# Two tiles share one reading of the merge weights, and the projections' bf16 copies are stored later

## The chip, the cores and the metric

One Trainium2 chip, all 8 of its cores. Each core runs the same program on its own two prompt sequences and its own four sample streams, and no core waits for another. The metric is the device time of the slowest core, in microseconds.

## The reference, cut to what matters

The network has two layers. Per layer, with h = RMSNorm(x) * (1 + scale) + shift:

```python
proj = h @ w_in            # -> [u_A, v_A, z_A | q_B, f_B, i_B, z_B | g_A, g_B], 1024 columns each
y_a = gelu(u) * (tril(W_s) @ LN(gelu(v)) + b_s) * silu(z_a)
# branch B, per head: f = lb + (1-lb) sigmoid(f_B), k = 1 - f
# S_t = diag(f_t) S_{t-1} + k_t i_t^T ;  o_t = S_t^T silu(q_t)
y_b = RMSNorm_head(o) * silu(z_b)
m = sigmoid(g_a) * (y_a @ w_pa) + sigmoid(g_b) * (y_b @ w_pb)
x = x + gate * (m @ w_o)
```

After both layers a final RMSNorm follows. shift, scale and gate come from silu(c) @ w_ada + b_ada. All weights arrive in float32. Outputs are y, the state S and, for the sample streams, the normalised v.

## The kernel before

A core's 4096 prompt tokens are 8 tiles of 512 (tiles 0 to 7); its 256 sample tokens are tile 8. A **unit** is one tile through one layer. The 18 units run in the order (tile, layer) = (0,0) (1,0) (0,1) (1,1) (2,0) (3,0) (2,1) (3,1) and so on, with the samples' two units near the end (units 15 and 17, numbered from 0). Activations stay in the core's on-chip memory, weights do not fit there.

The weights of one layer are 30 **blocks** of 1024 x 512. Blocks 0 to 13 are the projections (f, i, q, z_B, v, u, z_A), 14 to 21 the merge (each holds 128 columns of w_pa, w_pb, g_A and g_B), 22 and 23 are w_o, and 24 to 29 are w_ada, used once. Every unit reads blocks 0 to 23 in order, through a ring of four buffers (`wb`, NW = 4): 440 loads in the stream, 8 of them of w_ada.

A block is read in one of two ways. Either GpSimd's queue reads the float32 block from `wall` and the DMA converts it to bf16 on the way (a **cast**, 2 MB read, 1 MB written; `casts`, L1029), or SyncE's queue reads a bf16 copy from `wsc` (a **reload**, 1 MB; L1213). The copy is written once from the buffer (`keep`, L1198, a **store**), at a use that `kept_at` chooses: here at the first to fourth use of a layer, so all of units 0 to 7 hold casts (136 in the stream) and the rest hold reloads (304). A buffer takes its next block when TensorE is done with the last one and, where it was stored, when the store has landed.

TensorE (`pe_prog`) runs a fixed list. In a unit it does the **projection stage**: f and i, q, then a list of 32 groups (`dense_order`) into which the recurrence is woven: `scores`, `update` (L500), `outputs` (L511, L513), and, in z_A, the spatial matmul (L555). Then comes the **merge stage**: eight times the two gates and the two products, then eight groups of w_o. Each group is 8 matmuls of 128x512 into one of eight PSUM banks, taken in rotation; a group waits until the bank's last reader is done.

The decayed keys `kd` and the gated outputs `y_b` must be transposed. Units 0 to 7 do that on TensorE (`kt`, L449, and `yT`, L524; VectorE copies the results out, L887, L928). From unit 8 on (`by_dma`) SyncE issues DMA transposes (L1248, L1256), 8 of each per unit.

ScalarE does the activations and writes h; VectorE the scans, masks, states and the update of x; GpSimd makes the decayed keys (L1096), three operations per head group for the rsqrt of `y_b` (L1156, L1157, L1161), one product per z_A group (L1165), and the sums of squares for the next unit's norm (L1061, L1063; `norm_sums`), which stand in its program after the projection stage. Two tiles alternate, so the next unit's x is ready during the present merge stage.

Of the kernel before, what the change touches and what calls it, by code (L numbers as in the profile page):

```python
# [14 lines left out]
NT = 9  # L15
NPT = 8
# [34 lines left out]

def shape_of(t):
    if t < NPT:
        return dict(p=True, T=512, NB=4, seq=t // 4, first=t % 4 == 0, last=t % 4 == 3, segs=[(0, 512, t // 4)])
    return dict(p=False, T=256, NB=2, seq=None, first=True, last=True, segs=[(i * 64, i * 64 + 64, 2 + i) for i in range(4)])


def weight_order():

    out = []  # L60
    for u, (t, l) in enumerate(UNITS):
        for i in range(24):
            out.append((l, i))
            if i in ADA.get(u, {}):
                la, k = ADA[u][i]
                out.append((la, B_ADA + k))
    return out

ADA = {0: {11: (0, 4), 13: (0, 5)}, 1: {6: (1, 0), 9: (1, 1), 11: (1, 2), 13: (1, 3)}, 2: {11: (1, 4), 13: (1, 5)}}
# [12 lines left out]
def use_of(u):  # L85
    return sum(l == UNITS[u][1] for _, l in UNITS[:u])


def is_cast(u, b):

    return b >= B_ADA or use_of(u) <= kept_at(b)


def is_kept(u, b):

    return b < B_ADA and use_of(u) == kept_at(b)


def by_dma(u):

    return u >= 8
# [34 lines left out]
def build_nc():  # L136
    nc = bass.Bass("TRN2", target_bir_lowering=False)
# [11 lines left out]
    identb_d = dram_in("identb", [128, 128], BF16)  # L149
# [10 lines left out]
    with ExitStack() as es:  # L160
# [11 lines left out]
        kdT = sb("kdT", [128, 4, 1024], BF16); szb = sb("szb", [128, 4, 1024], BF16)  # L172
        gu = sb("gu", [128, 8, 512], BF16); ktl = sb("ktl", [128, 8, 512], BF16)
# [7 lines left out]
        identb = sb("identb", [128, 128], BF16); onesD = sb("onesD", [128, 128])  # L181
# [6 lines left out]


# [35 lines left out]
        def x_of(u, c):  # L225

            t, l = UNITS[u]
            if t == NPT and l == 0:
                return fr[:, (0, 1, 6, 7)[c // 2], c % 2 * 256:(c % 2 + 1) * 256]
            return xT[t % 2][:, c, :shape_of(t)["T"]]  # L230
# [20 lines left out]
        t_gu = tick("gelu_u", 8); t_z = tick("silu_za", 8); t_gt = tick("gate", 16); t_rn = tick("rstd_norm", 2, first=NU)  # L251
        t_rf = tick("rstd_final", 2, first=NT); t_xs = tick("x_squared", 8); t_h = tick("h_chunk", 8, 32); t_cst = tick("act_const", 0)
        s_ia = sem("i_scalar")

        s_id = sem("i_vector")
        t_xn = tick("x_normed", 8); t_w = tick("ln_k", 8); t_sc = tick("scan", 8)
        t_ext = tick("ends", 8); t_rel = tick("rel", 8); t_qx = tick("q_rel", 16, 8); t_kt = tick("kd_tok", 8, 0, first=8)
        t_bn = tick("bn", 12, 6); t_vn = tick("v_normed", 4); t_at = tick("A_masked", 32, 16)
        t_S = tick("S_next", 32); t_yb = tick("y_b", 8, 4); t_yT = tick("y_b_feat", 8); t_s = tick("s_gate", 8)
        t_ya = tick("y_a", 8); t_mp = tick("gated", 16); t_m = tick("merged", 8); t_xu = tick("x_next", 8, 32)  # L260
        t_fy = tick("x_final", 8, first=NT); t_mod = tick("mod", 0); t_dc = tick("dve_const", 0); t_su = tick("setup", 0)

# [8 lines left out]
        d_bo = sem("d_bsp_out"); d_bs = tick("d_bsp", 1, step=16); d_sp = [sem("d_sp0"), sem("d_sp1")]  # L271
        d_kt = [tick(f"d_kd_tok{i}", 0, 4, first=8, step=16) for i in range(2)]; d_yT = sem("d_y_feat")
# [25 lines left out]
        landed, kept, in_wsc, n_p, n_w, n_st = [], {}, {}, [0] * NW, [0] * NW, [0] * NW
        for w, (l, b) in enumerate(order):
            i = w % NW  # L300
            pos[(unit_w[w], b)] = w
            if is_cast(unit_w[w], b):
# [5 lines left out]
            if is_kept(unit_w[w], b):  # L308
# [25 lines left out]
        def pe_prog(e):  # L334
# [5 lines left out]
            def bank(tag, tick_, value, hold=False):  # L340
# [3 lines left out]
                if hold:  # L344
                    held.add(i)
# [1033 lines left out]
```

## Time and profile before

| | us |
|---|---|
| median of 2 runs | 3326.18 (3324.76 to 3327.59) |
| profiled execution | 3331.79 |
| its span on the slowest core | 3330.2 |
| spans of the eight cores | 3310.3 to 3330.2 |
| TensorE busy | 3123.7 (94%) |
| VectorE, ScalarE, GpSimd busy | 2067.4, 1629.8, 1478.5 |
| share of 16 DMA engines, queue of SyncE | 40.3% |
| share of 16 DMA engines, queue of GpSimd | 27.9% |

The span is cut into 40 slices of some 83 us. TensorE has most of its idle time in the first ten, where the DMA engines are busy at nine tenths or more, and in the last five, where the sample units are.

### The profile page before, as it was taken

The page shows a single profiled execution, that of the slowest core. Times are in us where ns is not written, and L with a number is a line of the kernel's source. Part 1 is how long each engine was busy: PE and PEld are TensorE (multiplying, and loading weights), DVE is VectorE, ACT ScalarE, POOL GpSimd, SP SyncE. Part 2 cuts the span into 40 slices and gives each one's busy share as a digit, 9 for nine tenths or more (in the row PEclk, how much of TensorE's full clock was granted, in tenths as well). Part 3 has the DMA queues.
Part 4 walks back from the last instruction along what each step waited for, and adds up shares of the span by engine and source line. Part 5 has one row for each costly group of instructions (what it writes and reads, how often), then busy time and mean ns, then how long its engine had stood idle before and what let it go on. Part 6 is the DMA issues. An engine that isn't in the chain of part 4 may idle for free.

```text
span 3330.2 us, 56774 instructions; the slowest of 8 cores (3310.3 to 3330.2 us)
## 1 busy us (share of the span) xinstructions
PE 3123.7 (94%) x18137; PEld 1571.6 (47%) x18462; DVE 2067.4 (62%) x3887; ACT 1629.8 (49%) x3978; POOL 1478.5 (44%) x1685
## 2 busy tenths in 40 slices
PE   5898899898999999999999999999999999979987
PEld 2444445444454544445454545444454545455446
DVE  4746557375584747577575747474766657457656
ACT  4524446273453626364453637373645455447363
POOL 4433526355352534545262525354453515363434
PEclk9999999999999999999999999999999999999998
DMA  9999978998787667677564544555455545685477
GB/s 162 192 186 172 185 142 139 187 171 209 160 225 196 181 167 191 155 203 222 174 200 158 153 158 154 170 165 177 162 199 166 151 162 162 220 271 198 148 221 245
DMA packets 170158, 604.29 MB, mean 181 GB/s; under 512 B 92176, under 2 KB 98704, under 8 KB 104720
## 3 DMA queue, kind: packets, MB, share of 16 engines
q1 hardware_dynamic: 148272, 445.44, 40.3%
q0 software_dynamic: 21600, 155.20, 27.9%
q8 instruction: 159, 2.61, 0.3%
q14 instruction: 127, 1.04, 0.1%
HBM read 648.82 MB, written 78.64 MB: 218 GB/s over the span
## 4 chain that ended last, share of the span: by engine, by line
PE 66%; DMA 11%; ACT 6%; DVE 6%; POOL 6%; issue 5%; SPq 0%; POOLq 0%; DVEq 0%; ACTq 0%
PE pb L406 46%; PE pb L413 14%; DMA sb_wb<-wall 8%; DMA wsc<-sb_wb 2%; POOL sb_xa L1038 2%; DMA sb_wb<-wsc 1%; ACT sb_h L642 1%; PE pb L500 1%; POOL sb_fr L1115 1%; POOL sb_kd L1096 1%; PE pb L511 1%; PE pb L513 1%; DVE sb_fr L860 1%; PE pb L475 1%; ACT sb_fr L691 1%
## 5 line engine op out<-in xcount | busy, mean ns | idle before, releaser
L406 PE MATMUL pb<-sb_h,sb_wb 128*128 128x512 bf16 (+1 forms) x6743 | 1495.6, 371 | 89.4 <-DMA sb_wb<-wall 47.0
L406 PEld LDWEIGHTS pb<-sb_h,sb_wb 128*128 128x128 bf16 x6912 | 671.1, 99 | 798.0 <-issue 126.8
L413 PE MATMUL pb<-sb_wb,sb_h 128*128 128x512 bf16 x3168 | 750.0, 384 | 36.2 <-DMA sb_wb<-wall 19.8
L998 DVE SCALAR_TENSOR_TENSOR sb_fr<-sb_fr,pb 128x512 f32<-128x512 f32 (+1 forms) x288 | 189.4, 658 | 663.9 <-PE pb L406 663.9
L770 ACT ACTIVATE sb_fr<-pb 128x512 f32<-128x512 f32 (+1 forms) x288 | 164.2, 574 | 729.5 <-PE pb L406 636.8
L413 PEld LDWEIGHTS pb<-sb_wb,sb_h 128*128 128x128 bf16 x3264 | 315.5, 99 | 393.6 <-issue 52.4
L1115 POOL TENSOR_TENSOR sb_fr<-sb_fr 128x512 f32<-128x512 f32 (+1 forms) x144 | 174.1, 1209 | 542.8 <-DVE sb_fr L863 542.7
L406 PE MATMUL pb<-sb_gu,sb_wb 128*128 128x512 bf16 (+1 forms) x1138 | 259.5, 369 | 4.8 <-DVE sb_gu L986 4.0
L406 PE MATMUL pb<-sb_kdT,sb_wb 128*128 128x512 bf16 (+1 forms) x1125 | 257.8, 368 | 1.4
L406 PE MATMUL pb<-sb_vtok,sb_wb 128*128 128x512 bf16 (+1 forms) x1133 | 240.0, 367 | 3.0 <-DVE sb_vtok L1000 0.6
L1029 POOL DMA_DIRECT2D sb_wb<-wall x136 | 79.0, 583 | 368.8 <-PE pb L406 306.5
L1165 POOL TENSOR_TENSOR sb_fr<-sb_fr,sb_gu 128x512 f32<-128x512 f32 (+1 forms) x144 | 161.1, 1119 | 179.0 <-ACT sb_fr L752 178.9
L1038 POOL TENSOR_TENSOR sb_xa<-sb_xa,sb_fr 128x512 f32<-128x512 f32 (+1 forms) x70 | 85.0, 1214 | 291.3 <-ACT sb_fr L654 282.4
L860 DVE TENSOR_TENSOR_SCAN sb_fr<-sb_rmask,sb_fr 128x512 f32<-128x512 bf16 (+1 forms) x144 | 188.1, 1306 | 33.4 <-ACT sb_fr L694 33.3
L762 ACT ACTIVATE sb_gu<-pb 128x128 f32<-128x128 f32 x544 | 142.8, 277 | 85.9 <-PE pb L513 80.0
L752 ACT ACTIVATE sb_fr<-pb 128x512 f32<-128x512 f32 (+1 forms) x144 | 82.3, 573 | 200.1 <-PE pb L406 165.3
L642 ACT ACTIVATE sb_h<-sb_xn,sb_mod 128x512 bf16<-128x512 f32 (+1 forms) x192 | 118.8, 680 | 113.2 <-DVE sb_xn L824 113.0
L406 PEld LDWEIGHTS pb<-sb_gu,sb_wb 128*128 128x128 bf16 x1152 | 113.4, 99 | 127.6 <-issue 4.5
L406 PEld LDWEIGHTS pb<-sb_vtok,sb_wb 128*128 128x128 bf16 x1152 | 112.4, 98 | 127.6 <-issue 10.1
L406 PEld LDWEIGHTS pb<-sb_kdT,sb_wb 128*128 128x128 bf16 x1152 | 113.2, 98 | 122.8
L1156 POOL TENSOR_SCALAR sb_ss<-sb_ss 128x4 f32<-128x4 f32 x136 | 28.4, 209 | 307.5 <-ACT sb_gu L762 306.9
L730 ACT ACTIVATE sb_Zb<-sb_S,sb_fac 128x128 bf16<-128x128 f32 x512 | 162.4, 391 | 2.0 <-DVE sb_S L920 1.6
(155 smaller groups left out, 4695.2 us busy)
## 6 DMA issues: line engine op xcount, KB each, us to landing
sb_wb<-wsc SPq DMA_DIRECT2D x304, 1024.0 KB, 5.6
sb_wb<-wall POOLq DMA_DIRECT2D x136, 1024.0 KB, 13.1
wsc<-sb_wb SPq DMA_DIRECT2D x48, 1024.0 KB, 8.3
yp<-sb_x SPq DMA_DIRECT2D x8, 2048.0 KB, 8.9
sb_x<-xp SPq DMA_DIRECT2D x7, 2048.0 KB, 13.4
sb_Bsp<-bspd SPq DMA_DIRECT2D x17, 512.0 KB, 7.7
sb_x<-xp POOLq DMA_DIRECT2D x1, 2048.0 KB, 10.8
sb_x<-spw POOLq DMA_DIRECT2D x1, 2048.0 KB, 18.8
```

The source lines that it names most:

```text
L406: ins = e.matmul(p_[:, :T], lhsT=w_[:, kc, j * 128:(j + 1) * 128], rhs=src[:, kc, :T], start=kc == 0, stop=kc == 7)
L413: ins = e.matmul(p_[:, :], lhsT=h_[:, kc, tb * 128:(tb + 1) * 128], rhs=w_[:, kc, :], start=kc == 0, stop=kc == 7)
L642: e.activation(out=hT[u % 2][:, c, c0:c1], in_=xn[:, c % 2, c0:c1], func=AF.Identity, scale=mod[:, l, 8 + c, sq_:sq_ + 1], bias=mod[:, l, ...
L730: e.activation(out=Zb[:, b % 2, h, :], in_=S[:, l, h, :], func=AF.Identity, scale=fac[:, h, b, 0:1]).then_inc(t_Zb.sem, 1)
L752: e.activation(out=E(k % 2)[:, :T], in_=pbank[where[("za", u, k)]][:, :T], func=AF.Silu)._wait_ge(full, nfull[("za", u, k)]).then_inc(t_z. ...
L762: e.activation(out=junk[n % 2][:, j * 128:(j + 1) * 128], in_=pbank[where[("o", u, n)]][:, j * 128:(j + 1) * 128], func=AF.Square, accum_o ...
L770: e.activation(out=gate[k % 4][:, :T], in_=pbank[where[("g", u, k)]][:, :T], func=AF.Tanh, scale=0.5)._wait_ge(full, nfull[("g", u, k)]).t ...
L860: e.tensor_tensor_scan(out=C(r)[:, :T], data0=rmask[:, 0:512] if q["p"] else rmask[:, 512:768], data1=E(r)[:, :T] if l else L(r)[:, :T], i ...
L998: e.scalar_tensor_tensor(out=gate[k % 4][:, :T], in0=gate[k % 4][:, :T], scalar=1.0, in1=pbank[where[("pm", u, k)]][:, :T], op0=ALU.add, o ...
L1038: e.tensor_tensor(out=xa[:, 0, :T], in0=xa[:, 0, :T], in1=C(c % 2)[:, :T], op=ALU.add)._wait_ge(t_xs.sem, t_xs.at(rnd, c + 1)).then_inc(t_ ...
L1115: e.tensor_tensor(out=W(r)[:, :T], in0=C(r)[:, :T], in1=W(r)[:, :T], op=ALU.subtract)._wait_ge(t_rel.sem, t_rel.at(u, s + 1)).then_inc(t_a ...
L1165: e.tensor_tensor(out=E(k % 2)[:, :T], in0=E(k % 2)[:, :T], in1=gu[:, k, :T], op=ALU.mult)._wait_ge(t_z.sem, t_z.at(u, k + 1)).then_inc(t_ ...
```

## The change

Consecutive units of one layer become **groups**: (0,1) (2,3) (4,5) (6,7) (8,9) (10,11), and the last six units stay single. In a group TensorE runs the projection stage of the first unit, that of the second, and then one merge stage for both (`merge_both`): each merge block is loaded once and serves eight groups in place of four, and w_o likewise. The stream has 380 loads in place of 440. Buffers `kdT` and `gu` exist twice, `mT` lies in `vtok` and `itok`.

The w_ada blocks move into the merge stage of group 0. Copies of merge blocks are stored at the second (layer 0) or first (layer 1) use by a group; copies of projection blocks at the third to sixth use of a unit. Casts are 164, reloads 216, stores 48 as before.

All transposes are DMA transposes; those of a group's first unit's `y_b` are issued in the second unit's projection stage. The norm of each second unit is made "beside": its sums of squares (L1260, L1262 of the new kernel) and its product with the rstd (L1268) are done by GpSimd inside the first unit's dense list. The first unit of a layer-1 group ("fast") gets its norm from squares that ScalarE makes as the first tile's w_o groups end. The first unit of a layer-0 group ("early") reads its x a second time, into `szb` and `ktl`; the second unit of such a group has a second copy in `gu1` and `kdT1`.

```diff
+GROUPS = [[u, u + 1] for u in range(0, 12, 2)] + [[u] for u in range(12, NU)]
+NORM[_u] = "plain" (u >= 14), "beside" (second units and 13), "fast" (layer 1), "early" (layer 0)
...
-def kept_at(b):
-    if b % 2 and b >= 5:
-        return 0 if b >= 15 else 1
-    return 2 if b in (0, 2, 6, 10, 14, 18, 22) else 3
+def kept_at(l, b):
+    if b >= B_MRG:
+        return 1 - l
+    return 2 + (b + 1) % 4
...
-def by_dma(u):
-    return u >= 8
...
+            def merge_both(g):
+                a, b = GROUPS[g]
+                for dc in range(8):
+                    w, w_ = weights()
+                    for u in (a, b):
+                        for j in range(2):
+                            gate_group(u, w_, 2 * dc + j)
+                    for u in (a, b):
+                        for j in range(2):
+                            merge_group(u, w_, 2 * dc + j)
+                    done(w)
+                    ada_block(g, dc)
+                    if dc == 6 and NORM[b + 1] == "early":
+                        stat(("norm", b + 1), 512)
+                w0, v0 = weights()
+                for dcc in range(4):
+                    out_group(a, v0, dcc, mTs[0])
...
+            for g, us in enumerate(GROUPS):
+                for u in us:
+                    projections(u)
+                if len(us) == 2:
+                    merge_both(g)
+                else:
+                    merge_alone(g)
...
+                    if beside and i % 2 == 0 and i < 16:      # GpSimd, dense list
+                        norm_sums(u + 1, i // 2)
+                    if beside and 20 <= i < 28:
+                        normed(u + 1, i - 20)
...
+            def k_tokens(u, hf):                               # SyncE
+                for h in range(4 * hf, 4 * hf + 4):
+                    e.wait_ge(t_kd.sem, t_kd.at(u, (h + 1) * (1 if shape_of(UNITS[u][0])["p"] else 2)))
+                    e.dma_start(out=kdTs[u % 2][:, :, h * 128:(h + 1) * 128], in_=kd[:, h % 4, :], transpose=True).then_inc(d_kt[hf].sem, 16)
```

TensorE, the merge stage of unit 0 before and of group 0 now (`sb_h` are gates, `sb_gu` and `sb_kdT` the products of y_a and y_b, `sb_scb` a w_ada block). Before:

```order
L374 MATMUL pb<-sb_scb,sb_wb 128x6 x32
L406 MATMUL pb<-sb_h,sb_wb 128x512 x32
L406 MATMUL pb<-sb_gu,sb_wb 128x512 x8
L406 MATMUL pb<-sb_kdT,sb_wb 128x512 x8
L406 MATMUL pb<-sb_h,sb_wb 128x512 x16
L406 MATMUL pb<-sb_gu,sb_wb 128x512 x8
```

Now:

```order
L471 MATMUL pb<-sb_h,sb_wb 128x512 x32
L471 MATMUL pb<-sb_gu,sb_wb 128x512 x8
L471 MATMUL pb<-sb_kdT,sb_wb 128x512 x8
L471 MATMUL pb<-sb_gu,sb_wb 128x512 x8
L471 MATMUL pb<-sb_kdT,sb_wb 128x512 x8
L437 MATMUL pb<-sb_scb,sb_wb 128x6 x32
```

One merge block now feeds eight groups of eight matmuls, where it fed four.

GpSimd, the middle of unit 0's dense list (`sb_rg` and `sb_xn` belong to the head groups of y_b, `sb_rsv` to LN of v, `sb_xa` to the next unit's norm). Before:

```order
L1156 TENSOR_SCALAR sb_ss<-sb_ss 128x4
L1157 TENSOR_TENSOR sb_rg<-sb_ss,sb_mhalf 128x4
L1161 TENSOR_TENSOR sb_xn<-sb_szb,sb_rg 128x512
L1151 TENSOR_SCALAR sb_rsv<-sb_mv 128x1
L1152 TENSOR_TENSOR sb_rsv<-sb_rsv,sb_mhalf 128x1
```

Now:

```order
L1260 TENSOR_TENSOR sb_xa<-sb_x 128x512
L1262 TENSOR_TENSOR sb_xa<-sb_xa 128x512
L1358 TENSOR_SCALAR sb_ss<-sb_ss 128x4
L1359 TENSOR_TENSOR sb_rg<-sb_ss,sb_mhalf 128x4
L1363 TENSOR_TENSOR sb_xn<-sb_szb,sb_rg 128x512
L1353 TENSOR_SCALAR sb_rsv<-sb_mv 128x1
L1354 TENSOR_TENSOR sb_rsv<-sb_rsv,sb_mhalf 128x1
L1260 TENSOR_TENSOR sb_xa<-sb_x 128x512
```

Two operations of the next unit's norm stand ahead of the head group's three, and more behind.

SyncE, unit 4 (`wsc<-sb_wb` is a store, `yp` the result of a finished tile, `xp` the next x). Before, from its first store on:

```order
L1198 DMA wsc<-sb_wb 128x4096
L1213 DMA sb_wb<-wsc 128x4096 x2
L1198 DMA wsc<-sb_wb 128x4096
L1213 DMA sb_wb<-wsc 128x4096
L1259 DMA yp<-sb_x 128x4096
L1213 DMA sb_wb<-wsc 128x4096
```

Now:

```order
L1432 DMA wsc<-sb_wb 128x4096
L1506 DMA sb_Bsp<-bspd 128x1024
L1455 DMA_TRANSPOSE sb_kdT<-sb_kd 128x4x128 x4
L1432 DMA wsc<-sb_wb 128x4096
L1468 DMA yp<-sb_x 128x4096
L1455 DMA_TRANSPOSE sb_kdT<-sb_kd 128x4x128 x4
L1472 DMA sb_x<-xp 128x4096
L1432 DMA wsc<-sb_wb 128x4096
L1468 DMA yp<-sb_x 128x4096
```

The reloads of that stage are gone (they are casts now), and transposes, a store of a second result and loads of x stand between the stores.

## Rows read from the trace of the kernel before

**Rows 1.** The page: engines and DMA over 40 slices.

```profile
PE   5898899898999999999999999999999999979987
...
DMA  9999978998787667677564544555455545685477
```

**Rows 2.** Stages of units 0 to 11: length, busy time by engine, clock, DMA share.

```profile
47.40:177.00 129.60, 118.95 (x780) 60.69 (x793) 100.16 (x211) 67.52 (x185) 67.30 (x83) 0.99 0.94 177
257.50:406.00 148.50, 122.43 (x855) 63.47 (x869) 89.36 (x178) 67.29 (x185) 72.79 (x89) 0.92 0.99 181
477.00:594.00 117.00, 113.63 (x788) 59.08 (x800) 90.03 (x176) 76.64 (x197) 64.83 (x84) 1.00 0.82 137
676.00:804.00 128.00, 114.20 (x723) 58.40 (x736) 95.76 (x184) 79.10 (x201) 72.72 (x90) 0.98 0.94 194
882.00:999.50 117.50, 112.16 (x719) 57.56 (x730) 91.87 (x178) 68.70 (x189) 65.19 (x80) 0.99 0.82 206
1069.50:1182.00 112.50, 111.67 (x726) 57.58 (x738) 88.30 (x171) 66.28 (x185) 59.69 (x72) 1.00 0.61 173
1809.00:1917.00 108.00, 107.37 (x660) 53.99 (x670) 78.50 (x155) 66.44 (x184) 56.72 (x67) 1.00 0.53 151
1917.00:1987.00 70.00, 69.55 (x319) 31.68 (x324) 32.38 (x50) 18.63 (x28) 20.06 (x17) 1.00 0.49 167
sum 2303.60, PE 2199.91 PEld 1072.33 DVE 1447.56 ACT 1113.03 POOL 1039.08; mean PE 91.66 PEld 44.68 DVE 60.32 ACT 46.38 POOL 43.29
```

**Rows 3.** Waits of TensorE from 47.4 to 1442 us: total, times, longest.

```profile
PE pb L406 <- DMA sb_wb<-wall: 41.7, 15, 5.5
PE pb L413 <- DMA sb_wb<-wall: 19.8, 7, 5.7
```

**Rows 4.** DMA queue of GpSimd, 177 to 257.5 us (merge stage of unit 0).

```profile
q0 software_dynamic: 1443, 10.51, 86.2%
```

**Rows 5.** The same queue, 477 to 594 us (projection stage of unit 2).

```profile
q0 software_dynamic: 2171, 15.82, 81.6%
```

**Rows 6.** DMA queue of SyncE, 1917 to 1987 us: reloads and one small load.

```profile
q1 hardware_dynamic: 1673, 11.61, 48.3%
```

**Rows 7.** DMA, 1809 to 1917 us: reloads and 16 transposes, us to landing.

```profile
DMA packets 10643, 16.33 MB, mean 151 GB/s; under 512 B 8912, under 2 KB 8912, under 8 KB 8912
q1 hardware_dynamic: 10631, 16.18, 52.7%
sb_kdT<-sb_kd SPq DMA_TRANSPOSE x8, 2.6
```

**Rows 8.** DMA issues in the first 36 us: KB each, us to landing.

```profile
sb_fac<-maskf SPq DMA_DIRECT2D x1, 80.0 KB, 30.7
sb_pv<-pv SPq DMA_DIRECT2D x1, 64.0 KB, 3.2
```

**Rows 9.** Timeline: start, us. TensorE transposes in unit 0, `update` in unit 9.

```profile
87.43 0.39 PE L449 MATMUL pb<-sb_identb,sb_kd 128*128 128x128 bf16 x4
87.66 1.89 PE L406 MATMUL pb<-sb_h,sb_wb 128*128 128x512 bf16 x8
...
1863.63 0.40 PE L500 MATMUL pb<-sb_itok,sb_kdT 128*128 128x128 bf16 x4
...
1868.28 0.40 PE L500 MATMUL pb<-sb_itok,sb_kdT 128*128 128x128 bf16 x4
```

**Rows 10.** Timeline of GpSimd in unit 9: keys, one head group, two norm operations.

```profile
1855.18 4.06 POOL L1096 TENSOR_TENSOR sb_kd<-sb_ktl,sb_fac 128x512 bf16<-128x512 bf16 x4
1871.02 0.19 POOL L1156 TENSOR_SCALAR sb_ss<-sb_ss 128x4 f32<-128x4 f32 x1 [2.82 <-ACT sb_gu L762]
1872.39 1.04 POOL L1161 TENSOR_TENSOR sb_xn<-sb_szb,sb_rg 128x512 f32<-128x512 bf16 x1
...
1925.13 1.04 POOL L1061 TENSOR_TENSOR sb_xa<-sb_x 128x512 f32<-128x512 f32 x1
1926.24 1.26 POOL L1063 TENSOR_TENSOR sb_xa<-sb_xa 128x512 f32<-128x512 f32 x1
```

More of the change, by code:

```diff
@@ L1 @@
 import numpy as np
-import ml_dtypes
 from contextlib import ExitStack
@@ L49 @@
 NU = len(UNITS)
+GROUPS = [[u, u + 1] for u in range(0, 12, 2)] + [[u] for u in range(12, NU)]
+GROUP_OF = {u: g for g, us in enumerate(GROUPS) for u in us}
+SIDE = {u: k for us in GROUPS for k, u in enumerate(us)}
+NORM = {0: "first"}
+for _u in range(1, NU):
+    if _u >= 14:
+        NORM[_u] = "plain"
+    elif SIDE[_u] or _u == 13:
+        NORM[_u] = "beside"
+    else:
+        NORM[_u] = "fast" if UNITS[_u][1] else "early"
+QUICK = [("norm", 0)]
+for _g, _us in enumerate(GROUPS):
+    if UNITS[_us[0]][1] == 1:
+        QUICK += [("final", UNITS[_u][0]) for _u in _us]
+    elif len(_us) == 2:
+        QUICK.append(("norm", _us[0] + 2))
+RSTDS = [("norm", 0)]
+for _u in range(1, NU):
+    RSTDS.append(("norm", _u))
+    if NORM[_u] == "early":
+        RSTDS += [("final", UNITS[_u - 2][0]), ("final", UNITS[_u - 1][0])]
+    elif _u > 12 and UNITS[_u - 1][1] == 1:
+        RSTDS.append(("final", UNITS[_u - 1][0]))
+RSTDS.append(("final", NPT))
+QUICK_ADDS = {tag: 6 if tag[0] == "norm" and tag[1] else 7 for tag in QUICK}
 def shape_of(t):
@@ L932, in dve_prog @@
                     d = i - 2 * NB
-                    if u and UNITS[u - 1][1] == 1 and i < 8:
-                        final(UNITS[u - 1][0], i, i + 1)
+                    if i < 8 and (ended or alone is not None):
+                        final(ended[1] if ended else alone, i, i + 1)
                     if 1 <= d <= 2 * NB:
@@ new lines, in projections, with merge @@
+                    load(1)
+            def merge(g):
+                u = GROUPS[g][-1]
+                t, l = UNITS[u]
+                q = shape_of(t)
+                alone = UNITS[u - 1][0] if u > 12 and UNITS[u - 1][1] == 1 else None
+                nxt_u = u + 1
+                for i in range(14, 24):
+                    if i == 15 and NORM[u] == "early":
+                        load_x(t + 1)
+                    if i == 16:
+                        y_features(u)
+                    if i == 14 and alone is not None:
+                        store_y(alone)
+                    if i == 17 and alone == 6:
+                        e.wait_ge(d_y[0], 16 * 4)
+                        e.dma_start(out=xT[0][:, :, 0:256], in_=xs_d[:, :, :]).then_inc(d_x[0], 16)
+                    if i == 17 and nxt_u < NU and NORM[nxt_u] == "early":
+                        e.wait_ge(d_yT, y_landed(u))
+                        for k in range(2):
+                            e.dma_start(out=x_early[k], in_=xp_d[UNITS[nxt_u][0], :, 4 * k:4 * k + 4, :]).then_inc(d_xe, 16)
```

809 lines of the change are left out of this document (483 added, 326 removed).

## The prediction

> **What bounds the kernel now.** I read the page first. TensorE is busy nine tenths of nearly every slice, and the slices with less are those in which the DMA engines stand at nine tenths or more [rows 1]. So most of the span is TensorE's own work, and what a change can win before the sample units lies in the first third. The table of stages says how much. From 47.4 to 2351 us there are 24 stages, 2303.6 us long, with TensorE busy 2199.9 [rows 2]. A projection stage with no shortage takes 108 us and a merge stage 70 (unit 9) [rows 2]. Twelve of each make 2136, so 168 us are above that floor. The waits say what they are: 61.5 us, in 22 waits, end with the landing of a cast [rows 3]; the rest is work that unit 9 doesn't have (transposes and w_ada blocks), a lower clock (0.92 in unit 1) [rows 2], and small waits.
>
> **How DMA work turns into time.** Multiply length by DMA share and compare [rows 2]. Unit 0: 122 us of work in 129.6. Unit 1: 147 in 148.5. Unit 3: 120 in 128. Unit 2: 96 in 117, where TensorE alone would need 108 plus 3.5 for its transposes (below). Unit 4: 96 in 117.5. Unit 5: share 0.61, 112.5, hardly above TensorE's own. My rule from these is that a stage takes the larger of TensorE's work and the DMA work, plus about 5 us (2 to 8) once the work is over 80% of the stage.
>
> **Prices of DMA work**, in us of all 16 engines. A cast: 0.862 x 80.5 us for 10.51 MB is 6.6 per MB, 6.9 for a block of 1.05 MB, when the engines are full [rows 4]; 0.816 x 117 for 15.82 MB is 6.3 when they are not [rows 5]. A reload: 0.483 x 70 for 11.61 MB is 2.9 per MB, 3.05 per block [rows 6]; I take the same for a store and 6.1 for 2 MB of x or y. A DMA transpose: 0.527 x 108 is 56.9 us, the 14.1 MB that aren't transposed take 41.0, and 15.9 are left for 16, so 1.0 each [rows 7].
>
> **The change part by part.**
>
> *Loads.* 88 reloads go (-268 us of DMA work), 28 casts come (+185), 128 DMA transposes come (+128), and six second copies of x (+37). The total is not less, so the question is where it lies.
>
> *TensorE's transposes.* Four of them move the next group by 0.23 us [rows 9]. 16 such packs in each of 8 units are 29 us of TensorE, all on its path. They go.
>
> *Merge stages.* A merge block now holds TensorE for 14 us, against 6.9 for the dearest load. Group 0 has 18 casts and 8 transposes, 132 us of work in a stage of 140 plus 8 w_ada blocks of about 1 us: 148. The others have at most 10 casts, 10 stores and 14 us of other transfers, 106 in 140. I take 148 and 5 x 141, together 853.
>
> *Projection stages.* Work, from the number of casts, reloads, stores, transposes and loads of x in each, at 6.9 per cast to unit 7 and 6.3 after:
>
> | unit | casts, reloads, stores | work | length |
> |---|---|---|---|
> | 0 | 14, 0, 0 (and 18 us of setup and x) | 123 | 128 |
> | 1 | 14, 0, 0 | 113 | 118 |
> | 2 | 14, 0, 0 | 106 | 113 |
> | 3 | 14, 0, 0 | 113 | 118 |
> | 4 | 14, 0, 3 (two y out, two x in) | 140 | 145 |
> | 5 | 11, 3, 4 | 119 | 124 |
> | 6 | 14, 0, 3 | 115 | 120 |
> | 7 | 11, 3, 4 | 113 | 118 |
> | 8 | 7, 7, 4 (two y out, two x in) | 112 | 117 |
> | 9, 10, 11 | 3 to 7 casts | 78 to 87 | 109, 112, 111 |
>
> They sum to 1433. With the merges that is 2286 where 2304 stand now: 18 us less. Groups 0 and 1 win 68, group 2 loses 40 (late stores mean that the projection stages of units 4 and 5 cast 25 blocks instead of 14), group 4 loses 10, the rest is even.
>
> *GpSimd.* In a first unit's dense list the period of a head group is 4.65 us on TensorE [rows 9]. GpSimd's head group takes 2.4, a pair of norm operations 2.4 [rows 10]: 4.8 in 4.65, where it had 2.8 us to spare. The bank of `outputs` is freed through this chain. Where DMA already holds the stage this is hidden behind it; in units 10 and 12 it isn't. Bounds are 0 (TensorE's eight banks absorb it) and 8 us each (four pairs late, the rsv operations, and the keys delayed by 9 us of norm work); I take 2 each, 4 in all, since the excess is 0.15 per pair. The norm work taken out of the merge stages gives nothing back: GpSimd idles there.
>
> *Norms and finals.* "Fast" needs its statistics two w_o groups after the first tile's last, 3.4 us, against an update, a square and a sum of 2.5: no wait. The final's statistics may hold TensorE 1 us in three groups: 3.
>
> *The six single units* keep their work.
>
> Sum: -18 + 4 + 3 = -11 on the profiled 3331.8, so 3321. The median lies 5.6 below the profiled execution, so **3315**. For the row of bounds: the overhead of 2 or 8 instead of 5 in nine stages is -27 or +27; GpSimd -4 or +50.
>
> **The transposes beside casts** are what the trace does not show: units 8 and later have no casts. What it shows is a small transfer beside them. The 64 KB of `pv` landed in 3.2 us before GpSimd's queue was busy; `maskf`, 80 KB, needed 30.7 [rows 8]. It and the three loads ahead of it are 8 rows per engine each, so 32 packets took 30.7 us, about one packet of a cast (6.9 / 8 = 0.86 us) to one of theirs. One transpose is 32 small packets per engine (8192 for 16) [rows 7]: by that rule one takes 28 us beside casts, where it lands in 2.6 in quiet [rows 7]. The other bound is that they move in larger packets and take twice the quiet landing. I take the second for the forecast, at no price of its own: the first four keys have some 20 us until `update`, and their landing doubled is still far inside it.
>
> The Trainium skill (DMA: Bandwidth & Descriptors, Queues, rings and completion order) says that an engine goes round its queues packet by packet, and that a packet holds many descriptors. By that rule a transpose would be a few turns and not 32, and the sum stays; the `maskf` rows speak for one row per turn.
>
> **Rivals.**
>
> *A. Transposes starve beside casts (slower).* Place: `update` in the projection stages of units 0 to 7, and VectorE's scaling of y_b^T. If a row waits for a cast's packet, four keys need over 100 us as long as casts are queued, so TensorE stands at the first `update` until the casts of its free buffers, up to 3 x 6.9 = 21 us, have run out; the second four keys cost 4.1 us on GpSimd [rows 10] and a landing more, and y_b^T the same again. I price it at 25 us per stage, 8 stages: +200, 3515; from 10 to 30 us per stage it is 3395 to 3555. It decides from 8 us per stage on. For: `maskf`. Against: the casts leave gaps at a share under 1. Chance 0.30.
>
> *B. Casts keep to 6.3 us (faster).* Fewer transfers per block and long merge stages could keep the engines below full. Then units 0 to 7 have 8 us less work each and 2 us of overhead: 116, 110, 110, 110, 133, 115, 110, 110, or 70 less, and unit 8 five: 3240. For: price and landing fell with load [rows 4, 5]. Against: eight cores still cast at once. Chance 0.20.
>
> *C. GpSimd becomes the bound in first units*, 8 us in seven of them: 3370. For: 4.8 in 4.65. Chance 0.12.
>
> **How the numbers follow.** The forecast has 0.38 and its own range is 3260 to 3375. 2% of 3326 is 66.5, about what a measurement of this kernel can tell from no change. Faster than 3260 is B, 0.20; slower than 3393 is A, 0.30; within is the forecast and C, 0.50. The range reaches from B's 3240, rounded to 3235, to 3460, which leaves out part of B (0.06) and the upper half of A (0.14).
>
> **What would show it.** In the profile after: 29 us less of TensorE's busy time; DMA share near 1 in the projection stages of units 0 to 8 and well under it in merges; the longest stage is unit 4's at 145; merges at 141. A shows as waits of `update` for DMA transposes whose landing is over 15 us, and VectorE waiting for y_b^T. B shows as projection stages of 110. C shows as waits of TensorE or VectorE for `sb_xn` of GpSimd in first units. The prediction is wrong if the transposes' landing beside casts is not near its quiet value, or if group 2 is not slower than before.

## The result, and the profile after

The changed kernel takes 3791.96 us (median of 11 runs, 3748.12 to 4013.32), the kernel before, run beside it, 3335.74 (10 runs). The ratio is 1.132, with a 95% interval of 1.128 to 1.137: some 440 us slower (0.132 x 3331), where 3315 was forecast and the range ended at 3460. Some executions of any of these kernels have a lower granted clock on one die or both and are longer (the medians above include some, and so are the longer times given for E1, E2 and E3 below); ratios and profiles here are of executions without that.

The profile after is of a second set of executions of the same kernel (its span 3771.8, on core 0). First the page: engines and DMA over 40 slices, and the two queues.

```profile
PE   5776895857957689778996899999998999988987
...
DMA  9788868879598885967449652656246554477566
...
q1 hardware_dynamic: 206096, 380.93, 38.6%
q0 software_dynamic: 25488, 182.46, 30.2%
```

In the first 24 slices TensorE is under nine tenths in 18, before in 6 [rows 1]. In 13 of these 24 the DMA engines are under nine tenths as well, where that was so in 1 before. So in half of this stretch neither of the two is full. The stages by windows (length, busy time of PE, PEld, DVE, ACT, POOL, then clock, DMA share, GB/s): the projection stages of units 0, 1, 2, 3, 4 and 8, and the merge stage of group 2.

```profile
46.60:206.50 159.90, 131.34 (x713) 61.95 (x711) 101.93 (x202) 76.70 (x197) 96.51 (x105) 0.90 0.82 154
206.50:388.70 182.20, 112.88 (x665) 55.00 (x663) 78.51 (x157) 67.58 (x185) 65.24 (x82) 0.83 0.88 93
...
533.40:702.50 169.10, 125.96 (x713) 60.22 (x711) 88.67 (x169) 86.27 (x209) 93.71 (x106) 0.89 0.79 101
702.50:890.30 187.80, 114.85 (x661) 54.47 (x659) 80.39 (x161) 77.58 (x197) 63.42 (x82) 0.82 0.93 98
1031.40:1215.40 184.00, 121.34 (x704) 59.33 (x702) 97.05 (x178) 81.51 (x204) 100.52 (x108) 0.85 1.01 165
1374.70:1511.50 136.80, 135.76 (x619) 61.26 (x620) 53.53 (x81) 33.00 (x52) 14.23 (x17) 0.99 0.60 144
1962.60:2122.10 159.50, 124.34 (x709) 59.69 (x708) 105.90 (x178) 81.74 (x204) 97.97 (x101) 0.89 0.88 189
```

The merge stages are as forecast. The projection stages shown are 30 to 67 us longer than those of [rows 2], and those of units 1 and 3 move 93 and 98 GB/s at a share near 0.9, where unit 1 moved 181 at 0.99 before [rows 2]. Share times length is 160, 175 and 186 us in units 1, 3 and 4, and the prediction's table had 113, 113 and 140 us of work: the DMA engines count as busy there while little moves. Who waits, in units 0 to 9 (46.6 to 2237.8 us; waiter, releaser: total, times, longest):

```profile
PE pb L552 <- DMA sb_kdT<-sb_kd: 213.2, 17, 44.1
PE pb L486 <- DMA sb_wb<-wall: 104.1, 12, 20.6
PE pb L471 <- DVE sb_fr L1137: 61.3, 6, 24.0
PE pb L471 <- DMA sb_wb<-wall: 20.2, 10, 3.4
...
POOL sb_kd L1301 <- DMA sb_kdT<-sb_kd: 189.3, 8, 35.1
```

L552 is `update`, released by the transposes of the keys; L1301 is GpSimd's second four keys, which need the buffers of the first four. The waits for casts, 61.5 before [rows 3], are 124 now. The third row is the end of a second unit: VectorE (L1137) is late since it stood at the transposes of y_b, here in unit 1 (206.5 to 388.7 us):

```profile
DVE sb_kdT L1128 <- DMA sb_kdT<-sb_szb: 30.6, 1, 30.6
```

The landings of the transposes, in unit 3 (702.5 to 890.3 us; eight of each, median us from issue to landing), to set against 2.6 in [rows 7]:

```profile
sb_kdT<-sb_kd SPq DMA_TRANSPOSE x8, 20.1
sb_kdT<-sb_szb SPq DMA_TRANSPOSE x8, 13.8
```

### The profile page after: what moved, and what is told of

It is laid out like the page before. It is cut to its first block, busy times and chain, and to the rows that moved or that the text cites. A ratio compares the mean times of both kernels' runs of the same rounds, so it can differ in the third digit from the quotient of the medians.

```text
span 4108.7 us, 55823 instructions; the slowest of 8 cores (4003.9 to 4108.7 us)
## 1 busy us (share of the span) xinstructions
PE 3752.3 (91%) x17956; PEld 1722.8 (42%) x17956; DVE 2019.7 (49%) x3767; ACT 1676.8 (41%) x4022; POOL 1537.9 (37%) x1741
## 4 chain that ended last, share of the span: by engine, by line
PE 68%; DMA 11%; SPq 5%; POOL 5%; ACT 4%; issue 4%; DVE 3%; another core or an unknown queue 1%; POOLq 0%; DVEq 0%; ACTq 0%
PE pb L471 48%; PE pb L486 14%; DMA sb_kdT<-sb_kd 6%; DMA sb_wb<-wall 3%; SPq L1464 2%; SPq L1455 2%; PE pb L552 1%; DMA sb_kdT<-sb_szb 1%; POOL sb_kd L1301 1%; PE pb L563 1%; PE pb L565 1%; PE pb L529 1%; POOL sb_fr L1367 1%; DVE sb_fr L1025 1%
## 5 line engine op out<-in xcount | busy, mean ns | idle before, releaser
L471 PE MATMUL pb<-sb_h,sb_wb 128*128 128x512 bf16 (+1 forms) x6912 | 1796.9, 423 | 38.4 <-DVE sb_fr L1137 20.8
L471 PEld LDWEIGHTS pb<-sb_h,sb_wb 128*128 128x128 bf16 x6912 | 744.0, 109 | 963.9 <-issue 942.0
L486 PE MATMUL pb<-sb_wb,sb_h 128*128 128x512 bf16 x3264 | 923.7, 445 | 74.7 <-DMA sb_wb<-wall 67.0
L884 ACT ACTIVATE sb_fr<-pb 128x512 f32<-128x512 f32 (+1 forms) x288 | 163.6, 574 | 894.1 <-PE pb L471 870.8
L1301 POOL TENSOR_TENSOR sb_kd<-sb_ktl,sb_fac 128x512 bf16<-128x512 bf16 x128 | 152.9, 1204 | 204.1 <-DMA sb_kdT<-sb_kd 204.0
L552 PE MATMUL pb<-sb_itok,sb_kdT 128*128 128x128 bf16 x576 | 63.4, 244 | 177.0 <-DMA sb_kdT<-sb_kd 155.7
L1086 DVE SCALAR_TENSOR_TENSOR sb_S<-sb_S,sb_fac,pb 128x128 f32<-128x128 f32 x528 | 148.1, 343 | 141.2 <-PE pb L552 138.0
L1091 DVE TENSOR_TENSOR sb_szb<-pb,sb_xn 128x512 bf16<-128x512 f32 x136 | 93.7, 689 | 211.8 <-POOL sb_xn L1363 211.8
L1072 DVE CAST_PREDICATED sb_ATs<-sb_maskA,pb 64x384 bf16<-64x384 uint32 (+1 forms) x136 | 72.0, 530 | 243.0 <-PE pb L529 234.9
L1140 DVE TENSOR_TENSOR sb_gu<-sb_fr 128x512 bf16<-128x512 f32 (+1 forms) x144 | 135.3, 940 | 87.5 <-POOL sb_fr L1367 85.5
## 6 DMA issues: line engine op xcount, KB each, us to landing
sb_wb<-wall POOLq DMA_DIRECT2D x164, 1024.0 KB, 10.3
```

What stands on the lines that cost most here:

```text
L471: ins = e.matmul(p_[:, :T], lhsT=w_[:, kc, j * 128:(j + 1) * 128], rhs=src[:, kc, :T], start=kc == 0, stop=kc == 7)
L486: ins = e.matmul(p_[:, :], lhsT=h_[:, kc, tb * 128:(tb + 1) * 128], rhs=w_[:, kc, :], start=kc == 0, stop=kc == 7)
L552: ins = e.matmul(pu[:, i * 128:(i + 1) * 128], lhsT=kdT[:, b + 2 * sub, h * 128:(h + 1) * 128], rhs=itok[:, b, h * 128:(h + 1) * 128], sta ...
L884: e.activation(out=gate[slot][:, :T], in_=pbank[where[("g", u, k)]][:, :T], func=AF.Tanh, scale=0.5)._wait_ge(full, nfull[("g", u, k)]).th ...
L1086: e.scalar_tensor_tensor(out=S_, in0=S_, scalar=f_, in1=pbank[where[("U", u, k, sub)]][:, i * 128:(i + 1) * 128], op0=ALU.mult, op1=ALU.ad ...
L1140: e.tensor_tensor(out=gus[u % 2][:, fc, :T], in0=C(fc % 2)[:, :T], in1=E(fc % 2)[:, :T], op=ALU.mult)._wait_ge(t_s.sem, t_s.at(u, fc + 1)) ...
```

## The experiments

Each is timed beside the kernel before on the same chip, but not all of them on one chip, so between experiments the ratios count. S says that transposes starve beside casts, L that the late copies are the cause, O that it is neither of these but the new order itself.

**E1. The changed kernel again.**

> The changed kernel again, to have a profile at the higher clock. Both theories: about 3765, with TensorE waiting some 150 us at the first updates of a unit for DMA transposes of the keys. If the clock column is 1.00 in the stages of units 9 to 14, the clock lost in units 0 to 8 is lost to the waits there and not to the program's order.

Measured: 3773.49 at the fastest of 4 runs (to 4064.55). Its profile is the one above. Both theories forecast this time and these waits, so E1 does not part them; the waits of `update` are 213 us, where some 150 were expected. The granted clock is 0.95 to 0.97 in the projection stages of units 10 to 12, and 1.00 in those of units 13 and 14.

**E2. The kernel before, with all transposes by DMA.**

```diff
 def by_dma(u):
-    return u >= 8
+    return True
```

With the transposes `by_dma` also moves `update` one place later and GpSimd's first four keys into the dense list. Units 8 and 9 of the kernel before have that order too, and take 109 and 108 us [rows 2].

> The kernel before, with one thing of the change: units 0 to 7 also transpose by DMA, beside their casts. Theory S (small packets of a transpose take turns with the large packets of casts, so a transpose lands in tens of us): 29 us of TensorE's transposes go and some 25 to 35 us per unit come, 3480 to 3560, with landings of 15 to 45 us in units 0 to 4 and about 3 from unit 8 on. Theory L (it is the load of the late copies and the new order that cost): DMA work grows by 128 us spread over 8 units, 3320 to 3370, landings under 10.

Measured: 3595.15 and 3801.12, so S is right in kind and its range, up to 3560, is missed by 35; profiled span 3593.6, 263 us over the 3330.2 before. The projection stages of units 0 and 2 are 214 and 211 us (129.6 and 117 in [rows 2]); unit 2, and its transposes:

```profile
581.40:792.80 211.40, 123.07 (x740) 60.61 (x752) 79.21 (x160) 76.41 (x196) 65.12 (x83) 0.79 0.95 90
...
sb_wb<-wall POOLq DMA_DIRECT2D x15, 1024.0 KB, 16.2
...
sb_kdT<-sb_kd SPq DMA_TRANSPOSE x8, 19.3
sb_kdT<-sb_szb SPq DMA_TRANSPOSE x8, 29.3
```

This one edit alone costs 263 us, against 442 for the whole change, so L falls as the whole cause. First the DMA view of two long stretches of that stage in nearly all of which transposes and casts are both queued (604 to 680 and 723 to 790 us):

```profile
DMA packets 4537, 6.49 MB, mean 85 GB/s; under 512 B 3858, under 2 KB 3858, under 8 KB 3858
q0 software_dynamic: 772, 5.54, 65.0%
q1 hardware_dynamic: 3762, 0.91, 35.3%
...
DMA packets 3764, 5.02 MB, mean 75 GB/s; under 512 B 3248, under 2 KB 3248, under 8 KB 3248
q1 hardware_dynamic: 3184, 0.77, 69.0%
q0 software_dynamic: 576, 4.19, 56.3%
```

The queue of SyncE moves small packets; 16 transposes are 8912 [rows 7], 557 each. So one transpose takes 11 to 12 us here (76 us for 3762 packets, 67 us for 3184), and the landings above are longer because several are queued at once. The casts move 772 and 576 packets, about half of what they do alone (1443 in 80.5 us [rows 4]). Then the slowest 20 us (735 to 755), and 5 us out of them (740 to 745) in 40 slices of 0.125 us:

```profile
GB/s 20 9 23 24 17 8 24 22 24 16 0 25 24 24 17 8 23 25 18 66 4 24 56 17 24 38 39 40 4 60 23 17 12 23 39 39 17 52 21 68
DMA packets 600, 0.52 MB, mean 26 GB/s; under 512 B 553, under 2 KB 553, under 8 KB 553
...
q1 hardware_dynamic: 549, 0.13, 128.3%
q0 software_dynamic: 51, 0.39, 64.2%
...
GB/s 0 0 0 0 68 33 0 0 0 68 27 0 0 0 68 27 0 0 0 68 29 4 0 0 68 14 10 0 0 68 20 10 0 0 70 4 197 0 0 68
DMA packets 144, 0.11 MB, mean 23 GB/s; under 512 B 134, under 2 KB 134, under 8 KB 134
```

Here 549 small packets take 20 us, so **one transpose takes 20 us at the worst**. The row of the 5 us shows the turns: packets start in bursts, every fifth slice, 0.63 us apart. The packets of the trace from 740 to 743 us say what a turn is: one cast packet of 8192 bytes, 0.62 us long, and some 16 small ones, most of them open for 0.62 or 1.25 us. In the 20 us the casts move 51 packets, where [rows 4] has 358 in 20 us. A share of 128% means that more than one small packet is open on an engine on average. Together 26 GB/s. It is not so bad all the time: 16 transposes at 20 us each would not fit into the stage's 211 us.

**E3. The changed kernel, with projection copies stored at the first use** (so the projection stages hold casts in units 0 and 2 alone; those of the merge stages stay, up to group 2).

```diff
     if b >= B_MRG:
         return 1 - l
-    return 2 + (b + 1) % 4
+    return 0
```

> The changed kernel, with the projections' bf16 copies stored at the first use instead of the third to sixth, so that casts stand in the projection stages of units 0 and 2 alone (the merge casts stay). Theory S: units 1, 3 to 8 and 11 lose their waits for transposes and units 0 and 2 keep 30 to 50 us each, 3350 to 3450. Theory O (the new order itself, with GpSimd's norm work in the dense list, costs): 3600 or more.

Measured: 3472.57 and 3585.16, profiled span 3470.9: 301 us less than the changed kernel's. The stages (units 0, 1, 2, 3) are shorter where the casts of that layer are gone, longer where they are not, with the same transposes in all four (unit 0 is 29 us longer than in E1, and holds 14 stores that E1 has later):

```profile
48.20:236.90 188.70, 129.45 (x705) 61.35 (x704) 102.72 (x202) 76.82 (x197) 93.84 (x102) 0.85 0.91 214
236.90:375.50 138.60, 108.38 (x672) 53.70 (x670) 79.07 (x157) 67.16 (x185) 58.73 (x71) 0.91 0.70 114
519.60:675.50 155.90, 125.77 (x708) 60.30 (x706) 88.68 (x169) 86.36 (x209) 92.22 (x103) 0.90 0.89 203
675.50:796.40 120.90, 108.30 (x667) 52.76 (x664) 80.41 (x161) 77.17 (x197) 57.50 (x71) 0.99 0.54 144
```

The 3350 to 3450 that S gave is missed by 23, so something besides the transposes is left. O had 3600 or more, and falls.

**E4. The changed kernel, with the transposes of units 0 to 11 on TensorE**, as `kt` and `yT` did.

```diff
+def by_dma(u):
+    return u not in (0, 1, 2, 3, 4, 5, 6, 7, 8, 9, 10, 11)
...
+                    if h >= 4 and not by_dma(u):
+                        kt(h - 4)
...
+                        for h in range(4):
+                            yT(4 * (n - NS - 2) + h)
```

> The changed kernel with the transposes of units 0 to 11 back on TensorE; merge order, norms and late copies stay. Theory S: the waits go, TensorE does 43 us more, and what remains is my forecast's DMA work less 8 to 16 us per stage: 3280 to 3360. Theory L: units 0 to 8 stay long because 164 casts are too many there, 3500 or more. Theory O: 3600 or more.

Measured: 3396.36 at the fastest, ratio to before 1.021 (1.017 to 1.024); span 3395.7, 376 us less than the changed kernel's. TensorE's waits for casts in units 0 to 11 (48.2 to 2248.4 us) are 28 us, under the 61.5 of [rows 3], with all the late copies in place:

```profile
PE pb L502 <- DMA sb_wb<-wall: 15.3, 6, 6.2
PE pb L487 <- DMA sb_wb<-wall: 12.8, 7, 4.0
```

L gave 3500 or more for this kernel and O 3600 or more, and both fall. So late copies cost little by themselves (unit 10 waits 6.2 us for a cast, where it had no casts before); they are dear because they put casts beside DMA transposes, in E1 in unit 1 and from unit 3 on. Spans in one table:

| | transposes on TensorE where casts are | all by DMA |
|---|---|---|
| kernel before | 3330 | 3594 (E2) |
| changed, copies at first use | not run | 3471 (E3) |
| changed, late copies | 3396 (E4) | 3772 (E1) |

S forecast 3280 to 3360 here: 36 to 116 us are still unexplained.

**E5. The sums of squares moved into the f and i stage** (units 2, 6, 10), TensorE's transposes to unit 7, fewer casts. For what E4 left open G says GpSimd's norm work, V VectorE's finals and copies, K the casts of the later copies.

```diff
+                    if s < 8 and sums_first:
+                        norm_sums(u + 1, s)
```

> A version meant to beat both: changed kernel with transposes on TensorE in units 0 to 7 and by DMA from unit 8 on, copies of the projection blocks stored at the third and second use in turn (so no cast is left beside a DMA transpose, and there are fewer of them), and in the first units of the layer-1 groups (2, 6, 10) the sums of squares moved from the dense list up into the f and i stage, where GpSimd waits for VectorE 17 to 37 us. Theory G: units 2, 6 and 10 fall from about 130 to 112 to 120 each, units 8 and 10 lose their casts: 3290 to 3330 in all, about the kernel before or 1% under it. Theory V or K: 3350 to 3390.

Measured: 1.021 (1.019 to 1.023). Units 2 and 6 got longer, 139.1 and 137.8 against 129.9 and 129.8 in E4. Unit 2 has the casts and the transposes that it had in E4, so there only the sums differ. TensorE now waits in it for the activation of q, 7.2 us where E4 had 1.3:

```profile
PE pb L487 <- ACT sb_xn L863: 7.2, 1, 7.2
```

That fits a chain (VectorE, GpSimd, ScalarE and back, once per head) in which GpSimd's free time was a part, so that each operation put into it delays the rest; the wait is the only trace of it shown here. The forecast of 3290 to 3330 fell, and the fastest time, 3395.78, is above the 3350 to 3390 of V and K too.

**E6 and E7. Is a turn as long as a cast's packet?** Each cast is issued as four pieces of 1024 columns, so that a packet carries a quarter; once in E2's kernel (E6) and once in the kernel before (E7, the control).

```diff
-e.dma_start(out=wb[w % NW]..., in_=wall[l, b]).then_inc(d_p[w % NW], 16)
+for c in range(4):
+    e.dma_start(out=wb[w % NW]...[:, 1024 * c:1024 * c + 1024], in_=wall[l, b][:, 1024 * c:1024 * c + 1024]).then_inc(d_p[w % NW], 16)
```

> The second experiment's kernel (before, all transposes by DMA), each cast issued as four pieces of 1024 columns, so that a row's packet is a quarter as long. Theory T (turns: a transpose moves one small packet per engine for each cast packet, and all 16 engines wait for the one that is in a cast packet, so 32 turns of 0.63 us make 20 us per transpose and the casts themselves crawl): a turn falls to about 0.16 us, landings beside casts from 20 to 50 us to 5 to 15, and the time from 3600 to 3700 to 3380 to 3470, less what the four issues per cast cost (next kernel). Theory F (the full engines, not the length of the packet, are what a transpose waits for): landings and time stay, 3550 to 3720.

> The kernel before with each cast issued as four pieces of 1024 columns, the control of the kernel ahead of it. 408 more issues on GpSimd's queue and four times the packets: if a packet has a fixed cost, casts get dearer than 6.9 us and units 0 to 3 longer, 3350 to 3420; if not, 3325 to 3350. The difference of the kernel ahead of it to this one is the price of the DMA transposes beside short cast packets: theory T says under 80 us, theory F 250 or more.

Measured: E6 1.067 (1.064 to 1.069), E7 1.018 (1.016 to 1.020), which is 60 us for the short packets alone and inside its 3350 to 3420. So beside short packets the transposes cost 161 us (0.0485 x 3328) against some 265 beside long ones. Unit 2 of E6, and 10 us in unit 1 with both kinds queued:

```profile
550.90:710.80 159.90, 119.25 (x755) 58.80 (x752) 83.28 (x160) 76.07 (x196) 88.69 (x128) 0.88 0.86 120
...
sb_kdT<-sb_kd SPq DMA_TRANSPOSE x8, 10.3
sb_kdT<-sb_szb SPq DMA_TRANSPOSE x8, 19.2
```

```profile
DMA packets 1637, 1.72 MB, mean 172 GB/s; under 512 B 903, under 2 KB 903, under 8 KB 1635
...
q0 software_dynamic: 826, 1.50, 92.9%
q1 hardware_dynamic: 809, 0.20, 16.4%
```

These 10 us move 172 GB/s, but the 26 of E2 are its worst stretch, so the two are not to be compared. Counted in the traces over all the time in which a transpose and a cast are both outstanding (324 us in E6, 416 in E2), it is 166 GB/s in place of 128, and the packets of one transpose take 5.6 us in place of 10.4. Unit 2 as a whole moves 120 GB/s in place of 90, and its landings are 10.3 and 19.2 us in place of 19.3 and 29.3. That is theory T in direction; a cast packet of 2048 bytes takes 0.17 us where the long one takes 0.62. F said that landings stay, and they don't. But neither theory has the size: T gave under 80 us for what is 161, F 250 or more. Only units 0 and 2 gain (163 and 160 us, from 214 and 211 in E2); units 1 and 3 are longer, 179 and 161 against 167 and 154. What a transpose waits for beyond the length of a packet is open.

**E8. How much do GpSimd's sums cost?** In E4's kernel, 14 of the 15 operations per second unit work on 16 of 512 columns. The squares of the other columns are left out, so this kernel's results are not the reference's.

```diff
+few = 16 if NORM[u] == "beside" and c else T
-e.tensor_tensor(out=xa[:, 0 if c == 0 else 1, :T], in0=x_of(u, c), in1=x_of(u, c), op=ALU.mult)
+e.tensor_tensor(out=xa[:, 0 if c == 0 else 1, :few], in0=x_of(u, c)[:, :few], in1=x_of(u, c)[:, :few], op=ALU.mult)
```

> The kernel of the fourth experiment (changed, transposes on TensorE up to unit 11) with most of GpSimd's sums of squares for second units taken away: of the fifteen operations per unit fourteen work on 16 of 512 columns. So the sum of squares of those units is that of one chunk, times eight; every operation, its place and its semaphore stay, and so does the product with the rstd. 17 us of GpSimd's 28 us of norm work per first unit go. Theory G (this work is what the first units' 22 us over 108 are): 10 to 18 us less in each of seven units, 3270 to 3330 against 3396. Theory V (VectorE's work, the finals and the copies, is what is late): 3370 to 3400.

Measured: 1.014 (1.013 to 1.016) against E4's 1.021: 22 us by the ratios, 27 by the profiled spans, and 2.7 to 6.1 in each of the seven units. That is far from G's 70 to 126; the time, 3370.92, lies at the edge of V's 3370 to 3400. E4's projection stages (units 1, 2, 10, 12) show what there is to explain; before, units 10 and 12 took 108.1 and 108.9.

```profile
190.40:302.70 112.30, 109.11 (x718) 55.64 (x717) 88.69 (x172) 67.42 (x185) 65.41 (x82) 1.00 0.75 130
449.00:578.90 129.90, 119.80 (x756) 59.47 (x754) 95.57 (x177) 86.16 (x209) 94.35 (x106) 0.99 0.65 115
...
1998.90:2133.60 134.70, 121.20 (x757) 61.17 (x755) 93.95 (x177) 86.38 (x209) 89.80 (x98) 0.96 0.52 138
2390.50:2521.60 131.10, 117.08 (x696) 56.71 (x695) 97.33 (x172) 80.04 (x203) 92.40 (x92) 0.99 0.66 205
```

About 4 us of each first unit of a group is a matter of where the cut lies (a second unit's first exponential, at which I cut, waits for y_a of the first, and the second stage is shorter by as much). Pairs are free of that: units 10 and 11 take 234.0 in E3, with no casts and quiet DMA transposes, and 220.7 before; units 8 and 9 238.1 and 216.9; unit 12 131.1 and 108.9. So a first unit costs 13 to 22 us more in the new order. Unit 10, whose pair loses 13, carries no final; units 8 and 12, which lose 21 and 22, also carry the finals of two tiles and loads of x. So some 13 us go with the norm made beside, of which E8 and E10 give back a part, and the 8 to 9 more may be the finals or the loads; no run parts these. In E9 both norm and double finals are gone from unit 6 on, and unit 8 takes 108.6 us as before. In unit 12 of E4 VectorE waits, and in unit 10 GpSimd:

```profile
DVE sb_szb L1143 <- POOL sb_xn L1426: 14.8, 6, 6.3
```

```profile
POOL sb_xa L1327 <- ACT sb_rT L758: 6.4, 1, 6.4
```

In unit 12 of the kernel before, the first of them reads

```profile
DVE sb_szb L925 <- POOL sb_xn L1161: 2.1, 2, 1.3
```

The second is GpSimd's first product with the rstd, standing 6.4 us ahead of the last head groups. Unit 10 has a third wait, for a cast:

```profile
PE pb L502 <- DMA sb_wb<-wall: 6.2, 1, 6.2
```

**E9. Groups only where casts crowd the DMA.** Units 0 to 3 in two groups, the rest single, with the norm in the merge stage before, transposes on TensorE in units 0 to 7.

```diff
-GROUPS = [[u, u + 1] for u in range(0, 12, 2)] + [[u] for u in range(12, NU)]
+GROUPS = [[u, u + 1] for u in range(0, 4, 2)] + [[u] for u in range(4, NU)]
...
-        return 1 - l
-    return 2 + (b + 1) % 4
+        return 0 if l or b % 2 else 1 + b // 2 % 2
+    return [2, 1, 2, 1, 3, 1, 2, 1, 3, 1, 2, 1, 3, 1][b]
```

> A version meant to beat both: only units 0 to 3 are in groups, the other 14 are single as in the kernel before (their norm in the merge stage before them, but for units 4 and 5), transposes on TensorE in units 0 to 7 and by DMA after, copies of projection blocks at the second to fourth use, of merge blocks at the first to third. By the fourth and fifth experiments groups 0 and 1 take some 400 and 388 us against 429.5 and 405.2 before, unit 4 loses 14 to 20 to the norm work, and all else is as before: 3285 to 3315 against 3329, a ratio of 0.987 to 0.996. If merging saves nothing once its norms are paid, 3330 to 3360.

Measured: 3302.66 at the fastest, ratio **0.9945** (0.9929 to 0.9960). Units 0 to 3 with their merges take 794 us against 835 before (groups: 405.7 and 388.3 against 429.5 and 405.2); unit 4 loses 13. The forecast, 0.987 to 0.996, holds.

**E10. E9 with the norm's products three places later**, and ScalarE's writes of h with them.

```diff
-                    if beside and 20 <= i < 28:
-                        normed(u + 1, i - 20)
+                    if beside and 23 <= i < 31:
+                        normed(u + 1, i - 23)
```

> The two-group version with the products of GpSimd for the next unit's norm, and ScalarE's writes of h, three places later in the dense list (23 to 30 and 24 to 31 where 20 to 27 and 21 to 28 stood). In the first units GpSimd's first product waits 5 to 6 us for the rstd, ahead of the last two head groups. Theory W (that wait, in front of head groups and so of VectorE's copies, is a part of the 20 us): 4 to 6 us less in each of units 0, 2 and 4, so 3290 to 3300 against 3310, if h still comes in time for the second unit. Theory B (GpSimd's sheer work is the cost, or h now comes late): 3305 to 3325.

Measured: 3298.54 median, 3293.12 at the fastest, ratio **0.989** (0.984 to 0.994), the best of all. GpSimd's wait for the rstd in unit 2, in E9 and in E10:

```profile
POOL sb_xa L1328 <- ACT sb_rT L759: 4.8, 1, 4.8
```

```profile
POOL sb_xa L1328 <- ACT sb_rT L759: 0.2, 1, 0.2
```

The projection stages of units 0, 1 and 2 fell by 2.1, 3.0 and 2.1 and the merge of unit 4 by 3.1, while unit 3 grew by 3.9: the wait went, and h now comes late to the second unit. Theory W had 4 to 6 us less in each of units 0, 2 and 4: its time, 3290 to 3300, came, and its places did not, as units 0 and 2 gave 2 each and unit 4 nothing before its merge. Units 0 to 4 together are 7 us shorter, and as the two intervals touch, the better time of the pair is likely and not shown.

## Why the prediction was wrong

**The failed step** is one sentence of it: "I take the second for the forecast, at no price of its own", of the transposes beside casts. The bound that I set aside was 28 us each, from `maskf` at a turn per row [rows 8]; E2 shows 11 to 12 over long stretches and 20 in the slowest, against 2.6 in quiet. The argument for the other, that they would move in larger packets, is refuted by 549 packets of 0.13 MB, 240 bytes each, in those 20 us. The Trainium skill (DMA: Bandwidth & Descriptors, Queues, rings and completion order) says that an engine drains a packet of many descriptors before it turns to the next queue. For these transfers the trace of E2 agrees on the turns and not on the many: from 740 to 745 us 133 small packets pass in 8 turns, about one per engine and turn, 240 bytes each, so a transpose needed some 32 turns and not a few. I had cited the page and the row beside each other, and weighed them the wrong way.

**The projection stages** of units 0 to 11 are 1876 us, and I had 1433: these 443 us are nearly the whole miss of 451 in the profiled span. With the transposes on TensorE they are 1489 (E4); two units in quiet, 8 and 9, are 6.5 longer with TensorE's transposes than without (244.6 in E4, 238.1 in E3), 3.3 each, where I took 3.6. Without them 1450 are left of my 1433. That the sums agree to about 1% is luck, and no proof of the table or of the rule "the larger of the two plus 5". By pairs of units E4, less 6.6 each, stands at 248, 239, 243, 239, 238 and 243 us, where I had 246, 231, 269, 238, 226 and 223: the DMA work of units 4 and 5 was priced too high, and what GpSimd costs the first units too low. Unit 2 of E4 shows both: 0.65 x 129.9 is 84 us of DMA work, where the table had 106, or 98 without its 8 transposes, and the stage takes 129.9 us, where I had 113. For the changed kernel the rule failed in its DMA term: at 1.0 us per transpose it had 113 us of work in unit 1, and share times length is 160. Two of its readings are loose, without effect on the sum: 0.816 x 117 over 15.82 MB is 6.0 per MB, and 6.3 is the price of a block; and 8192 are the packets of 256 bytes, out of the 8912 under 512 bytes in [rows 7].

**Merge stages**: 845.5 us, and 853 forecast, as reckoned.

**Rival A** had the place right (`update`, VectorE's scaling of y_b^T, landings over 15 us) and a chance of 0.30, and its size was half of what came: 25 us per stage in eight stages, 3515, at most 3555. Its sum let TensorE wait until the casts of the free buffers had run out. The trace of E2 shows that these casts slow down too, to half their rate over long stretches and to 51 packets where 358 go otherwise in the slowest. The next waits are for casts (124 us in the changed kernel), and the clock is 0.82 to 0.90 in those stages, in which TensorE stood idle for such waits, where it was 0.92 to 1.00. The 376 us between E1 and E4, with TensorE's 40 added, are 46 per stage over nine stages.

**Rival C** (GpSimd) was priced at 8 us in each first unit and my own term for it was 4 in all. First units lose 13 to 22 us each, unit 12 alone 22. The sums of squares, whose period of 4.8 in 4.65 us I had reckoned with, are the lesser part, 2.7 to 6.1 us by E8. What I had left out is the single wait for the rstd, in front of the last head groups, and the products behind it; E10 removes the wait and gets back 2 us per first unit. What the rest of unit 10's 13 us is stays open (E4's wait for a cast there is no part of it: the 13 are from E3, where unit 10 has no casts), and the 8 us more of units 8 and 12 stand where the finals of two tiles and loads of x are, which was not tested.

**Rival B** had the cheaper cast right, where nothing is transposed by DMA: unit 1 of E4 has 14 casts in 0.75 x 112.3 = 84 us, at most 6.0 each, and its stage is 112 where I had 118. It didn't show in the changed kernel, whose unit 1 takes 182.

**What would show it**: of the two signs of being wrong, the first came, landings of 20.1 and 13.8 us in unit 3 where quiet ones take 2.6. The second did not: group 2 is slower than before, as forecast, but by 110 us (480 against 370) and not by 40, and for another reason. The longest stage was unit 3 at 187.8, not unit 4 at 145 (it had 184). TensorE's 29 us can't be read from its busy time, which the lower clock raised from 3123.7 to 3191.8.

## What to carry to other kernels

A stage's DMA work may be added up only over transfers that leave each other alone; where two kinds have never run together in a trace, and one row hints at a turn per packet, the dear bound is the forecast. Before moving transposes from a busy engine to the DMA, look at what else is queued at that time, or do it only where no casts are, as the kernel before did. Idle time of an engine inside a chain, or just behind the value that its next instruction needs, is not room for more work: look at where the instruction would stand and who is behind it.

## What the runs showed of the hardware

DMA transposes and casts queued together slow **each other**: 85 and 75 GB/s in all over stretches of 76 and 67 us, 26 in the slowest 20 us (E2), against 131 for casts alone (10.51 MB in 80.5 us [rows 4]). A transpose takes 11 to 12 us there and 20 at the worst, where it lands in 2.6 in quiet [rows 7]. In the worst stretch packets start every 0.63 us, some 16 small ones and one or two of a cast, and a cast packet takes 0.62 us. With cast packets a quarter as long, 0.17 us each, unit 2 moves 120 GB/s in place of 90 (E6), while the kernel with casts alone loses 1.8% by it (E7). It looks as if a transpose's packets on all engines wait for the one engine that is in a cast's packet; E6, in which only the packets are shorter, speaks for it, but there a transpose's packets take 5.6 us, and a quarter of E2's 10.4 would be 2.6, so the mechanism is argued and not shown. And a DMA share near 1 is not a full rate: unit 1 of the changed kernel has 0.88 at 93 GB/s, unit 1 before 0.99 at 181 [rows 2].
